# Weight, gate and residual applied to the expert rows at eviction, and a combine that only adds

**Profile.** One profiled execution on the slowest core, in us unless ns is written; L12 is line 12 of the kernel. 1 busy time (PEld: TensorE's weight loads), 2 busy tenths in 40 slices (PEclk: granted clock), 3 DMA queues, 4 the chain that ended last, 5 costly groups with the idle time before them and its releaser, 6 DMA issues. The chain is left out here.

```text
span 2641.4 us, 67871 instructions
## 1 busy us (share of the span) xinstructions
PE 2384.7 (90%) x27948; PEld 1456.3 (55%) x27949; DVE 1095.7 (41%) x2600; ACT 761.1 (29%) x1879; POOL 389.9 (15%) x481
## 2 busy tenths in 40 slices
PE   6999999999996899999999997899999999999960
PEld 4787787877875667777776764332333323332220
DVE  1456565565654355555656556011111111111118
ACT  1444535445352123232232321121122212221212
POOL 1111211212111122121212210010110101100000
PEclk8999999999997899999999998799999999999985
DMA  9021211212118422222222222934545596999958
GB/s 342 19 87 49 97 49 69 77 49 97 49 71 330 167 94 90 106 90 106 74 97 91 91 74 89 419 148 192 209 142 231 200 363 247 387 387 388 391 217 365
DMA packets 54246, 451.84 MB, mean 171 GB/s; under 512 B 7884, under 2 KB 8944, under 8 KB 32528
## 3 DMA queue, kind: packets, MB, share of 16 engines
q1 hardware_dynamic: 37656, 391.25, 37.9%
q0 software_dynamic: 10656, 38.80, 3.8%
q10 hardware_dynamic: 5720, 18.66, 1.8%
HBM read 367.43 MB, written 87.56 MB: 172 GB/s over the span
## 5 line engine op out<-in xcount | busy, mean ns | idle before, releaser
L1833 PE MATMUL ps<-arena 128*32 128x512 f32 x4608 | 510.4, 600 | 26.4 <-DMA arena<-wex 26.4
L453 PE MATMUL ps<-arena 128*128 128x128 f32 x3072 | 354.8, 276 | 14.7 <-ACT arena L599 14.7
L453 PEld LDWEIGHTS ps<-arena 128*128 128x128 f32 x3072 | 349.3, 193 | 27.3 <-ACT arena L599 24.5
L1833 PEld LDWEIGHTS ps<-arena 128*32 128x32 f32 x4608 | 149.9, 111 | 379.9 <-issue 364.7
L1127 PE MATMUL ps<-arena 64*64 64x64 f32 x8704 | 298.0, 221 | 30.0 <-ACT arena L1362 9.5
L1127 PEld LDWEIGHTS ps<-arena 64*64 64x64 f32 x8704 | 276.9, 136 | 61.0 <-issue 60.3
L1847 PE MATMUL ps<-arena 128*32 128x512 f32 x2304 | 265.3, 601 | 8.9 <-DMA arena<-wex 7.9
L1272 PE MATMUL ps<-arena 128*128 128x512 f32 x480 | 222.0, 605 | 0.0
L2060 DVE TENSOR_TENSOR arena<-arena,ps 128x256 f32<-128x256 f32 x72 | 29.9, 415 | 462.3 <-ACT arena L1891 462.3
L468 PE MATMUL ps<-arena 128*128 128x512 f32 (+1 forms) x512 | 213.9, 555 | 0.0
L1891 ACT ACT_TABLE_LOAD x36 | 46.2, 1283 | 581.6 <-PE ps L1833 581.6
(11 more groups left out here) (350 smaller groups left out, 2871.9 us busy)
## 6 DMA issues: line engine op xcount, KB each, us to landing
arena<-wex SPq DMA_DIRECT2D x105, 2048.0 KB
mid<-arena SPq DMA_DIRECT2D x16, 2568.0 KB, 8.5
arena<-mid SPq DMA_DIRECT2D x16, 2568.0 KB, 9.8
arena<-ada SPq DMA_DIRECT2D x12, 2048.0 KB, 9.4
arena<-y SPq DMA_DIRECT2D x16, 1024.0 KB, 7.5
arena<-x SPq DMA_DIRECT2D x31, 512.0 KB, 5.8
arena<-x ACTq DMA_DIRECT2D x17, 512.0 KB, 10.3
arena<-w_in SPq DMA_DIRECT2D x4, 2048.0 KB, 39.5
```

The source lines that it names most:

```text
L453: mm = pe.matmul(bank[name][:, at:at + P], V["w_in"][g][:, kk, at:at + P], V["hT"][:, kk, :], start=(kk == 0), stop=(kk == KD - 1))
L1833: mm = pe.matmul(bank[("HA", "HB")[g]][rows[j], :], xT[:, kk, rows[j]], slot[j][:, at:at + 2 * FH], start=(kk == 0), stop=(kk == KD - 1))
```

**Starting point.**

| what | us |
|---|---|
| median of 3 runs | 2643.57 |
| the runs | 2638.8 to 2650.39 |
| the profiled execution's own time | 2643.21 |
| its span | 2641.4 |
| TensorE busy | 2384.7 (90%) |
| VectorE busy | 1095.7 (41%) |
| ScalarE busy | 761.1 (29%) |
| GpSimd busy | 389.9 (15%) |

**Task.**

```python
h2 = modulate(rms_norm(x, norm2_g[l]), sh2, sc2)
x = x + gt2[:, None, :] * hier_moe(h2, ...)

# in hier_moe: top-1 group, then top-2 experts in it
top_w = jax.nn.softmax(top_val, axis=-1) * grp_gate[:, None]
# rows sorted by expert and padded; for each block of rows
yb = (silu(xblk @ w1[e]) * (xblk @ w3[e])) @ w2[e]
out = zeros.at[row_tok].add(yb * row_w[:, None])
```

**Change tried.** The router weight of a row now multiplies `h` in VectorE's second SwiGLU product, once per row, from a table `row_w` made by the same one-hot products. After the down products VectorE copies the two PSUM banks to `gated`, multiplies it by the gate (held in two PSUM banks), and adds the gathered row times `row_res`: the gathered row is the normalized one, and `res_w` is its mean square times its reciprocal root, that is its root mean square, kept for the first of the token's two rows and zero for the second. The sum is written in place into the gathered row's buffer, one of three that rotate, and scattered from there. The combine only adds two rows. The loops of TensorE, VectorE and GpSimd are written out three blocks at a time, x is turned through one PSUM bank in two halves, GpSimd's last waits are on gathers issued three blocks ahead, the one-hot products take eight turns of four columns instead of four of eight, and x1 and the gate are no longer loaded again. The core of the diff:

```diff
-COLS_PER_TURN = 8
+COLS_PER_TURN = 4
...
                 dve.tensor_scalar(W["xn2"], x1_of(t), W["rs2"][:, 0:1], None, ALU.mult).then_inc(S["xn2"], 1)
+                dve.tensor_tensor(V["res_w"][:, bass.ds(2 * t, 1)], W["ms2"], W["rs2"], ALU.mult)
...
-                    ("row_tok", NB + 1), ("row_y", NB + 1), ("idx_now", 1), ("idx_y", 1), ("need", 2 * PIECES * NB), ("load", 3 * NLOAD), ("nblk", 1)):
+                    ("row_tok", NB + 3), ("row_y", NB + 3), ("idx_now", 1), ("idx_y", 1), ("w_now", 1), ("res_now", 1), ("need", 2 * PIECES * NB), ("load", 3 * NLOAD), ("nblk", 1)):
         W[name] = a.take(w)
     h_at = V["keep_end"] + LANES * SLOT + D
-    W["ysb"] = arena[:, h_at:h_at + D]
-    assert COLS_PER_TURN * (NB + 1) <= D // 2 and COLS_PER_TURN * P <= D
-    W["lo_hot"] = [split(w, COLS_PER_TURN) for w in (W["xT"], W["ysb"])]
-    W["hi_hot"] = [split(W["xg"][:, D // 2 * i:D // 2 * i + COLS_PER_TURN * (NB + 1)], COLS_PER_TURN) for i in range(2)]
-    W["tokf"] = W["xg"][:, D - NB - 1:]
-    W["part"] = W["xg"][:, D // 2 - P - 1:D // 2 - P]
-    assert COLS_PER_TURN * (NB + 1) + P <= D // 2
-    W["iota"] = W["xg"][:, D // 2 - P:D // 2]
+    tables_at = h_at + 2 * FE + D
+    W["gated"] = arena[:, h_at:h_at + D]
+    W["row_w"] = arena[:, tables_at:tables_at + NB]
+    W["row_res"] = arena[:, tables_at + NB:tables_at + 2 * NB]
+    W["ring"] = [W["xg"], V["rows1"], V["gt2"]]
+    W["gt2"] = V["gt2"]
+    HOTS = 3 * COLS_PER_TURN * NB
+    assert 2 * NB <= 6 * NT and 2 * HOTS <= D and 2 * COLS_PER_TURN * P <= D and P + NB + 4 <= D
+    W["lo_hot"] = [split(W["xT"][:, D // 2 * i:D // 2 * i + COLS_PER_TURN * P], COLS_PER_TURN) for i in range(2)]
+    W["hi_hot"] = [W["xg"][:, HOTS * i:HOTS * i + HOTS].rearrange("p (f c n) -> p f c n", f=3, c=COLS_PER_TURN) for i in range(2)]
+    W["iota"], W["tokf"], W["part"] = (V["rows1"][:, lo:hi] for lo, hi in ((0, P), (P, P + NB + 3), (P + NB + 3, P + NB + 4)))
...
+def by_threes(eng, nblk, step):
+
+    with eng.Fori(0, NB // 3) as u:
+        for i in range(3):
+            with eng.If(3 * u + i < nblk):
+                step(3 * u + i, i)
+    for b in range(NB // 3 * 3, NB):
+        with eng.If(nblk > b):
+            step(b, b % 3)
...
-    bank = dict(zip(("HA", "HB", "HT", "X0", "X1", "Y0", "Y1"), ps))
+    bank = dict(zip(("HA", "HB", "HT", "X", "G0", "Y0", "G1", "Y1"), ps))
+    ring = W["ring"]
...
-            def gather(b):
+            def gather(b, n):
                 pool.tensor_copy(W["idx_now"].bitcast(I32), W["row_tok"][:, bass.ds(b, 1)])
                 pool.drain()
-                pool.indirect_dma_start(W["xg"], None, dram["xn2"],
+                pool.indirect_dma_start(ring[n % 3], None, dram["xn2"],
                                         bass.IndirectOffsetOnAxis(ap=W["idx_now"], axis=0)).then_inc(S["xg"], 16)
 
-            def scatter(b):
-                pool.wait_ge(S["y_read"], b + 1)
+            def scatter(b, n):
+                pool.wait_ge(S["y_done"], b + 2)
                 pool.tensor_copy(W["idx_y"].bitcast(I32), W["row_y"][:, bass.ds(b, 1)])
                 pool.drain()
-                pool.indirect_dma_start(dram["y"], bass.IndirectOffsetOnAxis(ap=W["idx_y"], axis=0), W["ysb"],
+                pool.indirect_dma_start(dram["y"], bass.IndirectOffsetOnAxis(ap=W["idx_y"], axis=0), ring[n % 3],
                                         None).then_inc(S["y_out"], 16)
 
             nblk = pool.value_load(W["nblk"][0:1, 0:1], min_val=1, max_val=NB)
-            gather(0)
-            with pool.Fori(0, NB) as b:
-                with pool.If(b < nblk):
-                    pool.wait_ge(S["x_turned"], b + 1)
-                    gather(b + 1)
-                    scatter(b)
-            scatter(nblk)
+            gather(0, 0)
+            pool.wait_ge(S["xg"], 16)
+            gather(1, 1)
+            pool.wait_ge(S["gt2_moved"], 1)
+            pool.sem_inc(S["passed"], 1)
+            pool.wait_ge(S["xg"], 32)
+            gather(2, 2)
+            def rows_of(b, n):
+                scatter(b, n)
+                pool.wait_ge(S["y_out"], b * 16 + 16)
+                pool.sem_inc(S["passed"], 1)
+                pool.wait_ge(S["xg"], b * 16 + 48)
+                gather(b + 3, n)
+
+            by_threes(pool, nblk, rows_of)
+            pool.wait_ge(S["xg"], nblk * 16 + 48)
+            pool.sem_inc(S["passed"], 1)
 
...
-                    mm = pe.matmul(ps[5][:, 0:NB + 1], W["lo_hot"][u % 2][:, i, :], W["hi_hot"][u % 2][:, i, :],
+                    mm = pe.matmul(split(ps[5][:, 0:3 * NB], 3), W["lo_hot"][u % 2][:, i, :], W["hi_hot"][u % 2][:, :, i, :],
...
-            def turn_x(b):
-                pe.wait_ge(S["xg"], 16 * b + 16)
-                for g in range(2):
-                    for i in range(4):
-                        c = 4 * g + i
-                        mm = pe.transpose(bank[f"X{g}"][:, P * i:P * i + P], W["xg"][:, P * c:P * c + P], ident)
...
+            def turn_x(b, n, g):
+                if g == 0:
+                    pe.wait_ge(S["xg"], 16 * b + 16)
+                else:
+                    pe.wait_ge(S["xT"], 2 * b + 1)
+                for i in range(4):
+                    c = 4 * g + i
+                    mm = pe.transpose(bank["X"][:, P * i:P * i + P], ring[n % 3][:, P * c:P * c + P], ident)
...
-                    turn_h(0)
-                    turn_x(b + 1)
-                    weights(2)
-                    pe.wait_ge(S["hT"], 2 * b + 1)
-                    pe.wait_ge(S["y_read"], b + 1)
-                    down(0, 0)
-                    turn_h(1)
-                    down(0, 1)
-                    pe.wait_ge(S["hT"], 2 * b + 2)
-                    down(1, 0)
-                    down(1, 1).then_inc(S["phases"], 1)
+            def block_of(b, n):
...
+                pe.wait_ge(S["xT"], 2 * b + 1)
+                pe.sem_inc(S["passed"], 1)
+                weights(0)
+                up(0, 0, range(0, 4))
+                up(0, 1, range(0, 4)).then_inc(S["phases"], 1)
+                pe.wait_ge(S["xT"], 2 * b + 2)
+                pe.sem_inc(S["passed"], 1)
+                weights(1)
+                up(1, 0, range(4, 8)).then_inc(S["up"], 1)
+                up(1, 1, range(4, 8)).then_inc(S["phases"], 1)
+                turn_h(0)
+                turn_x(b + 1, n + 1, 0)
+                weights(2)
+                pe.wait_ge(S["hT"], 2 * b + 1)
+                pe.wait_ge(S["y_read"], b + 1)
+                down(0, 0)
+                turn_h(1)
+                down(0, 1)
+                turn_x(b + 1, n + 1, 1)
+                pe.wait_ge(S["hT"], 2 * b + 2)
+                down(1, 0)
+                down(1, 1).then_inc(S["phases"], 1)
+
+            turn_x(0, 0, 0)
+            turn_x(0, 0, 1)
+            by_threes(pe, nblk, block_of)
...
+            def turned_x(b, g):
+                act.wait_ge(S["x_turned"], 2 * b + g + 1)
+                for i in range(4):
+                    c = 4 * g + i
+                    a = act.activation(xT[:, c, :], bank["X"][:, P * i:P * i + P], ACT.Identity,
                                        scale=V["s2"][:, c:c + 1], bias=V["b2"][:, c:c + 1])
                 a.then_inc(S["xT"], 1)
 
             act.wait_ge(S["tables"], 1)
             nblk = act.value_load(W["nblk"][0:1, 0:1], min_val=1, max_val=NB)
-            turned_x(0)
+            act.activation(bank["G0"][:, :], W["gt2"][:, 0:512], ACT.Copy)
+            act.activation(bank["G1"][:, :], W["gt2"][:, 512:], ACT.Copy).then_inc(S["gt2_moved"], 1)
+            turned_x(0, 0)
+            turned_x(0, 1)
             with act.Fori(0, NB) as b:
                 with act.If(b < nblk):
                     for g, name in enumerate(("HA", "HB")):
                         if g == 0:
                             act.wait_ge(S["up"], b + 1)
-                            act.wait_ge(S["y_out"], b * 16 + 16)
+                            act.wait_ge(S["y_done"], b + 1)
                         else:
                             act.wait_ge(S["phases"], b * PIECES + 3)
                         act.activation(h[:, FH * g:FH * g + FH], bank[name][:, 0:FH], ACT.Sigmoid).then_inc(S["sg"], 1)
-                    turned_x(b + 1)
-            for t in range(NT):
-                act.dma_start(W["x1"][t], dram["x1"][P * t:P * t + P, :]).then_inc(S[f"x1_in{t // FLIGHT}"], 16)
-            act.wait_ge(S["y_out"], nblk * 16 + 16)
-            act.sem_inc(S["passed"], 1)
+                    turned_x(b + 1, 0)
+                    turned_x(b + 1, 1)
 
...
-                dve.tensor_tensor(hi, W["iota"][:, 0:NB + 1].unsqueeze(1).to_broadcast([P, COLS_PER_TURN, NB + 1]),
-                                  per_channel(W["hif"][:, cols], NB + 1), ALU.is_equal)
+                dve.tensor_tensor(hi[:, 0], W["iota"][:, 0:NB].unsqueeze(1).to_broadcast([P, COLS_PER_TURN, NB]),
+                                  per_channel(W["hif"][:, cols], NB), ALU.is_equal)
```

(184 more changed lines are left out.)

6 lines of the change are left out of this document (1 added, 5 removed).

**Effect.** The edit hardly moved the run time (+0.5%).

The changed kernel took 2657.63 us as the median of 13 runs (2653.21 to 2666.95), beside 2646.75 us of the kernel before over 13 runs (2638.8 to 2652.72). The ratio is 1.005, with a 95% interval from 1.0037 to 1.0064. The change made the kernel slower, where 2637 us were forecast, and the median lies above the forecast's range (2617 to 2653). Whether it is slower by more or by less than 0.5% the interval leaves open.

What follows compares the result with a forecast made beforehand. Matmuls were taken to set the pace in the blocks, with DMA and VectorE's chain in the combine. Terms -10 + 3 - 10 + 9.5 + 1 = -6.5 from 2643.57 gave 2637 us, between 2617 and 2653.

Steps and rivals of the forecast that it cites:

- the cost of the split: In the expert blocks: only four transposes of x left beside the first turn of `h` cost +3 us.
- the shorter cover of `hT`: At the first turn of `h`: with only four transposes of x beside it, about 0.1 us a block comes back.
- the scatter's buffer no longer lies over `h`: In the blocks: sigmoid waits of 21.9 us and waits of 16.5 us behind them ease, taking 10 us off.
- The tripled loop bodies: Loops written three blocks at a time: unknown, given nothing, because the loop before fetched almost no instructions.
- a rival: Three-fold bodies stall TensorE or VectorE work delays down products, 0.5 us a block: 2655 us; slower by over 0.5%: 0.15.
- The combine: From first y load to end: 25.2 MB at 420 GB/s plus start and tail, 66 us for 76.5, so -10.
- The way into the combine: After the last down product: added VectorE work and unused gather, less eased contention, about +9.5 us in all.
- VectorE's four added operations: After the last down product, before the scatter: two multiplies and two multiply-adds, about 2.7 us.
- The unused gather: At the last block's end GpSimd gathers unused rows and waits for them: 9.1 us.
- Less contention: On the way from the last down product into the combine: gives 2 us back.
- The tables: Ahead of the experts: VectorE works some 5 us more, mostly hidden behind the wait for weights: +1 us.

**Why the prediction was wrong.**

**The main cause: the transposes of x split into two groups, with a third change between products and transposes in each block.** The change turns the eight 128-column tiles of x through one PSUM bank instead of two, so the second four transposes moved to a place of their own between the down products. In plain blocks, those in which no new weights are awaited, TensorE then went from one turn of `h` (its two transposes) to the next in 22.92 us, before in 22.48. Two parts make the 0.44 us. The group standing alone took 0.59 us and made the products around it 0.13 us longer, where the same four transposes beside others take 0.43: +0.29. And four transposes no longer cover VectorE's first copy of `hT`: +0.15. With the second group moved beside the second turn of `h`, and nothing else altered, a plain block took 22.63 us and the kernel 1.0023 (1.001 to 1.0036) of the time before instead of 1.005. With all eight transposes together again and every other part of the change kept (both halves of a row multiplied by one half of the gate, to free a PSUM bank), it took 22.48 us and the kernel 2646.15 us instead of 2657.63, 1.0003 (0.9989 to 1.0017) of the time before. That undoes the slowdown.

The Trainium skill, page "TensorEngine Tiling (Array Packing)", section "Key Properties", says that changing the tiling mode drains TensorE, other than changing the tile. The traces agree in kind: where the 128x32 products of a plain block give way to 128x128 transposes, the weight loads stand idle for 0.84 us before the first of the new shape, where it is 0.30 us between groups of four within the products. They don't separate a drain from a weight load that couldn't be pulled ahead.

**First failed step: the cost of the split, put at +3 us, was about 12.** That is what the run with the transposes together gained (11.5 us by the medians, 12 by the ratios, give or take 5). Counted by blocks it is more: 27 plain blocks at 0.44 us are 11.9 us, and in the other eight the 0.72 us behind the start of the down products stay, since the 0.28 us saved ahead of it are swallowed by the wait for weights: 5.8 us, 17.7 in all. The difference is not settled; in that run's profile the waits for weights were longer. Of the two parts, the 0.1 us a block for the shorter cover of `hT` was about right, 0.15 measured. The price of leaving the products for transposes once more was put at nothing, though the trace before has it: two transposes alone take 0.37 us there from start to start, and each four more beside them 0.43.

**Second failed step: "the scatter's buffer no longer lies over `h`, -10 us", was worth nothing.** The waits were real (21.9 us of ScalarE, 16.5 us of TensorE ahead of turns of `h`) and they went away, but behind them stood the weights. They fell in the first block and in the eight in which new experts' weights stream in, at 385 to 432 GB/s up to the start of the down products; in six of these eight TensorE stood idle right ahead of the down products even before the change. From the end of the block before to that start it was 166.5 us over the eight blocks before and 169.3 after. The kernel before with a row buffer of its own for the scatter, and nothing else of the change in its blocks, lost the sigmoid's waits for the scatter entirely and took 1.0011 (0.9999 to 1.0023) of the time. In its trace the down products waited 29.3 us for weights instead of 8.9.

The moved buffer also moved a loss. After idle time in a block with new weights, TensorE's granted clock fell to half (1.2 GHz) for a stretch and rose again: in five of these eight blocks before, in all eight after. Before, that lay ahead of the down products, with waits still to come, but for two blocks in which it lengthened the down products by 0.7 and 0.2 us. After, in three of the eight, it lay in the down products, and the part from their start to VectorE's copy took 9.95 us instead of 8.37: 3.8 us more in all than before. In the kernel with only the row buffer changed it was three of eight too (9.1 to 9.3 us for 7.7). So the moved buffer seems to bring this with it; with one profile of each kernel that isn't shown.

**The tripled loop bodies were given nothing, which was nearly right.** Each return costs about 0.15 us (0.09 to 0.30), 1.4 us over the plain blocks. The prediction had a rival in which these bodies or the longer VectorE work at the block ends cost 0.5 us a block. The loss came out near that size, but by another mechanism: with both kept and the transposes together, plain blocks took 22.48 us, as before. VectorE was busy 239 us of the 861 in the blocks, before 130 of 836.

**The combine came out better than forecast.** From the first load of y to the end it is 62.8 us for 76.5, against a forecast of 66. The 25.17 MB now run at some 420 GB/s to the last slice but one of 40; before, the last four slices had 29 to 193. Dropping the x1 loads, doubling the size of the y loads and shortening VectorE's chain of 3.8 us a tile were not tried apart, so how the 13.8 us divide between them is open.

**The way into the combine cost 3.7 us, forecast +9.5.** VectorE's four added operations are 2.9 us (1.28 + 1.42 and gaps), as forecast. The unused gather behind the last scatter was put at 9.1 us and is worth 4.3, since without it the time from the last multiply-add to the first load of y fell from 10.9 to 6.6 us. Less contention was put at 2 us and gave 4.7: the last scatter, no longer beside the loads of x1, landed 3.4 us after its issue instead of 8.1. The other 1.2 us lie between that landing, the gather aside, and the first load of y.

**The tables, forecast +1, cost 0.8 us** from their first instruction to the first load of weights.

Together: behind the start of the tables the profile after is 15.9 us longer: 0.9 up to the first block's copy, 12.7 in plain blocks, 12.4 in those with new weights, 3.7 on the way into the combine, less 13.8 in it. The medians differ by 10.9 us, and the interval of the ratio is 10 to 17. Of the 12.4 us, 5.8 are the split and 3.8 the clock; the last 2.8 lie ahead of the down products, and there two profiles with the same code on TensorE are 4.4 us apart (169.2 and 164.8), so they aren't put down to anything.

**What to carry to other kernels.**

Count how often TensorE changes between shapes in a loop body, not only what each group costs: here one change more cost 0.3 us in a block of 22.5 for the same instructions, and with what it uncovered some 12 us in all, about as much as the new combine gained. Before crediting a removed wait, look at what the same engine waits for next in the same block: where a stream of weights sets the moment, as in most of the blocks that waited here, taking away a wait ahead of it gains nothing. And when a buffer or PSUM bank is to be given up for a new step, price first what the code that had it will have to do instead.

**What the runs showed of the hardware.**

- A group of 128x128 transposes between 128x32 products costs more alone than beside another: 0.59 + 0.13 us for four alone, 0.43 us for four joined to two others.
- The same low clock costs nothing or 1.6 us by where it falls. In one block before, it fell on the second up products (8.77 us for 64 instead of 7.07) while weights were still coming, and the down products still waited 1.07 us for them. In three blocks after, it fell on the down products, behind the last wait, and these took 1.6 us longer. In the row below, from one of the three, 16 products take 3.20 us instead of 1.92.
- Loop bodies of some 1,200 products and weight loads on TensorE cost only about 0.15 us a return (0.09 to 0.30), and the instruction queue fetched 0.08 MB from 1726 to 2590 us.
- A scatter of 512 KB landed 3.4 us after its issue, and 8.1 us where the loads of x1 ran beside it.

```profile
2531.37 3.20 PE L1866 MATMUL ps<-arena 128*32 128x512 f32 x16 [3.44 <-issue]
```
